# The rope part of the latent attention scores on 64 rows, two key blocks on the two halves of the array

**Profile.** One profiled execution on the slowest core, in us unless ns is written; L12 is line 12 of the kernel. 1 busy time (PEld: TensorE's weight loads), 2 busy tenths in 40 slices (PEclk: granted clock), 3 DMA queues, 4 the chain that ended last, 5 costly groups with the idle time before them and its releaser, 6 DMA issues.

```text
span 4398.3 us, 76033 instructions; the slowest of 8 cores (4325.9 to 4398.3 us)
## 1 busy us (share of the span) xinstructions
PE 4135.6 (94%) x28176; PEld 2454.3 (56%) x28328; DVE 1883.8 (43%) x3752; ACT 1413.8 (32%) x2844; POOL 161.3 (4%) x262
## 2 busy tenths in 40 slices
PE   6998978699999998999999999999999999999998
PEld 4785545456566664555455555555555555555554
DVE  3455434322233332466124761258612476134752
ACT  3354434341212222455013440134301343013330
POOL 0100000000000000000000000000000000000000
PEclk9999989899999999999999999999999999999999
DMA  8565999777766446796576555765557655575554
GB/s 223 166 170 74 112 127 133 99 127 95 104 106 101 97 103 198 209 219 201 190 244 200 187 187 205 234 199 188 193 181 234 199 187 193 181 243 199 187 170 172
DMA packets 188827, 751.86 MB, mean 171 GB/s; under 512 B 23300, under 2 KB 44260, under 8 KB 180372
## 3 DMA queue, kind: packets, MB, share of 16 engines
q1 hardware_dynamic: 156948, 552.97, 38.4%
q0 software_dynamic: 31520, 194.01, 27.1%
HBM read 838.16 MB, written 136.86 MB: 222 GB/s over the span
## 4 chain that ended last, share of the span: by engine, by line
PE 84%; DMA 8%; DVE 2%; issue 2%; another core or an unknown queue 2%; ACT 1%; SPq 0%; DVEq 0%; ACTq 0%; POOL 0%; POOLq 0%
PE wide L901 77%; PE bank L901 7%; DMA wd<-w_dn_bf 3%; DMA w<-w_gate_bf 2%; DMA w<-w_up_bf 2%; DMA MOs<-os 1%; DVE x L1329 1%; DMA x<-xT 1%; DMA wl<-w_lat 1%; ACT pt L1222 0%; PE tbank L1029 0%; DVE vh L1332 0%; DVE kh L1332 0%; ACT L1175 0%
## 5 line engine op out<-in xcount | busy, mean ns | idle before, releaser
L901 PE MATMUL wide<-h,w 128*128 128x410 bf16 (+2 forms) x10653 | 1931.8, 339 | 25.5 <-DMA w<-w_gate_bf 13.5
L901 PEld LDWEIGHTS wide<-h,w 128*128 128x128 bf16 x10672 | 1030.2, 98 | 888.1 <-issue 40.9
L901 PE MATMUL wide<-hid,wd 128*128 128x410 bf16 x3440 | 612.3, 339 | 26.3 <-DMA wd<-w_dn_bf 26.3
L1329 DVE SCALAR_TENSOR_TENSOR ac<-u,vecs_sb,ac 128x410 f32<-128x410 f32 (+1 forms) x860 | 552.6, 643 | 48.7 <-ACT ac L1299 2.5
L901 PEld LDWEIGHTS wide<-hid,wd 128*128 128x128 bf16 x3440 | 336.0, 98 | 301.7 <-issue 40.0
L1299 ACT ACTIVATE ac<-u,vecs_sb 128x410 f32<-128x410 f32 (+1 forms) x430 | 313.7, 729 | 454.1 <-DVE u L1326 335.9
L1326 DVE TENSOR_TENSOR u<-wide,rs 128x410 f32<-128x410 f32 (+3 forms) x516 | 255.7, 510 | 214.3 <-PE wide L901 195.7
L1218 ACT ACTIVATE pt<-wide 128x1024 bf16<-128x1024 f32 x224 | 229.2, 1023 | 299.2 <-PE wide L901 284.9
L1326 DVE TENSOR_TENSOR x<-wide,x 128x410 f32<-128x410 f32 x160 | 93.6, 585 | 503.2 <-PE wide L901 503.2
L1326 DVE TENSOR_TENSOR tm<-wide,sg 128x410 f32<-128x410 f32 x160 | 92.8, 584 | 408.0 <-PE wide L901 403.9
L1271 ACT ACTIVATE sg<-wide,vecs_sb 128x410 bf16<-128x410 f32 x156 | 93.9, 603 | 473.0 <-PE wide L901 472.8
(11 more groups left out here) (215 smaller groups left out, 3355.7 us busy)
## 6 DMA issues: line engine op xcount, KB each, us to landing
w<-w_up_bf SPq DMA_DIRECT2D x430, 512.0 KB, 4.2
w<-w_gate_bf SPq DMA_DIRECT2D x160, 512.0 KB, 4.5
wd<-w_dn_bf SPq DMA_DIRECT2D x80, 704.0 KB, 4.8
wd<-w_dn_bf SPq DMA_DIRECT2D x80, 672.0 KB, 6.2
w_up_bf<-w_up POOLq DMA_DIRECT2D x43, 1024.0 KB, 18.0
w<-w_out_bf SPq DMA_DIRECT2D x80, 512.0 KB, 4.1
x<-xT SPq DMA_DIRECT2D x16, 2048.0 KB, 11.7
w<-w_omla_bf SPq DMA_DIRECT2D x80, 256.0 KB, 5.0
```

The costliest lines, as they stand in the source:

```text
L901: return pe.matmul(out, lhsT=lhsT, rhs=rhs, start=start, stop=stop, **kw)
L1329: return ve.scalar_tensor_tensor(out=out, in0=in0, scalar=scalar, in1=in1, op0=op0, op1=op1)
```

**Timings so far.**

| | us |
|---|---|
| time, median of 3 (lowest to highest) | 4390.03 (4375.99 to 4393.06) |
| profiled execution: its own time | 4399.84 |
| profiled execution: span of the slowest core (core 4) | 4398.3 |
| spans of the eight cores | 4325.9 to 4398.3 |
| PE busy | 4135.6 (94%) |
| DVE busy | 1883.8 (43%) |
| ACT busy | 1413.8 (32%) |

**Task.**

```python
def rope(x, cos, sin):
    half = x.shape[-1] // 2
    x1, x2 = xf[..., :half], xf[..., half:]
    return jnp.concatenate([x1 * cos - x2 * sin, x2 * cos + x1 * sin], axis=-1).astype(x.dtype)
...
    q_nope, q_pe = q[..., :QK_NOPE_DIM], q[..., QK_NOPE_DIM:]     # 128, 64
    k_nope, v = kv[..., :QK_NOPE_DIM], kv[..., QK_NOPE_DIM:]
...
    q_pe = rope(q_pe, cos[:, None, :], sin[:, None, :])       # per-head rotary query
    k_pe = rope(k_pe_raw, cos, sin)                           # single rotary key shared by heads
...
        s = (jnp.einsum('bqhd,bkhd->bhqk', qn, k_nope).astype(jnp.float32)
             + jnp.einsum('bqhr,bkr->bhqk', qp, k_pe).astype(jnp.float32)) * scale
        s = jnp.where(kpos[None, :] <= qpos[:, None], s, -jnp.inf)
        p = jax.nn.softmax(s, axis=-1).astype(v.dtype)
        return jnp.einsum('bhqk,bkhd->bqhd', p, v)
```

**Modification.** Each query's rope halves are first multiplied by cos and sin into a new tile `qt`, then added by a matmul with a 0/1 matrix `foldb` ("qf"), which leaves the sum on both halves of the partitions; ScalarE evicts it into `q2`. The fold is issued at the head of the unit after the one that made the query. In a score step both nope matmuls come first, and then the two rope matmuls, each with 64 rows: key block 0 on rows 0 to 63, key block 1 on rows 64 to 127. The tile `qt` takes the place of the third stage-3 weight buffer, so its load moves from head 4 to head 7.

```diff
         def q_unit(rope, c0, n):
+            fold_last()
             qn_bank[h] = P.bank(ring, banks)
-            add("q", h=h, rope=rope, c0=c0, n=n, bank=qn_bank[h], norm=lat_norm[(15, 0)])
+            s = add("q", h=h, rope=rope, c0=c0, n=n, bank=qn_bank[h], norm=lat_norm[(15, 0)], qt=nth("qt") if rope else None, qt_free=qf_banks[-2] if rope and len(qf_banks) > 1 else None)
+            if rope:
+                to_fold.append(s)
+
+        def fold_last():
+            if to_fold:
+                s = to_fold.pop(0)
+                qn_bank[h] = P.bank(ring, banks)
+                add("qf", h=h, q=s, c0=s.c0, n=s.n, bank=qn_bank[h])
+                qf_banks.append(qn_bank[h])
...
         def v_unit(tg):
+            fold_last()
...
-            for n in range(3, NW3):
+            for n in range(2, NW3):
                 w3[(0,) + WORDER[n]] = w3_load(0, *WORDER[n], head=(v_bank[7], qn_bank[7]))
...
-            loads.setdefault(30, []).append(lambda h=h: w3.update({(0,) + WORDER[h - 2]: w3_load(0, *WORDER[h - 2], head=(v_bank[h], qn_bank[h]))}))
+            if h < 4:
+                loads.setdefault(30, []).append(lambda h=h: w3.update({(0,) + WORDER[h - 2]: w3_load(0, *WORDER[h - 2], head=(v_bank[h], qn_bank[h]))}))
...
+            elif kind == "qf":
+                W.wait_ge(bank_free[s.q.bank[0]], s.q.bank[1] + 1)
+                b = open_bank(s.bank)
+                mm(bank[b][:, 0:s.n], foldb[:], qt2[s.q.qt % 2][:, 0:s.n], True, True).then_inc(bank_full[b], 1)
             elif kind == "s":
...
-                for (kb, j, off) in s.parts:
-                    ap = wide[s.i % 2][:, 512 * j + off:512 * j + 512]
-                    cl = slice(s.c0 + off, s.c0 + 512)
-                    qn, qp = [qF[:, r, cl] if s.what == "flex" else q2[:, 2 * (s.h % 2) + r, cl] for r in range(2)]
-                    mm(ap, kh[s.h % 2][:, kb * 128:kb * 128 + 128], qn, True, False)
-                    i = mm(ap, kpe[:, kb * 128:kb * 128 + 128], qp, False, True)
+                for rope in range(2):
+                    for (kb, j, off) in s.parts:
+                        ap = wide[s.i % 2][:, 512 * j + off:512 * j + 512]
+                        cl = slice(s.c0 + off, s.c0 + 512)
+                        q = qF[:, rope, cl] if s.what == "flex" else q2[:, 2 * (s.h % 2) + rope, cl]
+                        if rope:
+                            i = mm(ap, kpe[64 * j:64 * j + 64, kb * 128:kb * 128 + 128], q[64 * j:64 * j + 64, :], False, True)
+                        else:
+                            i = mm(ap, kh[s.h % 2][:, kb * 128:kb * 128 + 128], q, True, False)
                 i.then_inc(s_full, 1)
...
+            elif kind == "qf":
+                b, k = s.bank
+                W.wait_ge(bank_full[b], k + 1)
+                copy(q2[:, 2 * (s.h % 2) + 1, s.c0:s.c0 + s.n], bank[b][:, 0:s.n]).then_inc(bank_free[b], 1)
...
-                    tt(q2[:, 2 * (s.h % 2) + 1, c], bank[b][:, 0:s.n], csq[:, c], ALU.mult).then_inc(bank_free[b], 1)
+                    if s.qt >= 2:
+                        W.wait_ge(bank_full[s.qt_free[0]], s.qt_free[1] + 1)
+                    tt(qt2[s.qt % 2][:, 0:s.n], bank[b][:, 0:s.n], csq[:, c], ALU.mult).then_inc(bank_free[b], 1)
```

More of the change, by code:

```diff
@@ L218, in make_plan @@
     head_end = {}
+    qf_banks = []
     def head_units(h, ring, banks):
-        units = []
+        units, to_fold = [], []
         def k_unit(tg):
@@ L647, in build_program @@
     Ow = wide[2][:].rearrange("p (s c) -> p s c", c=256)
+    TOP_ = 212832
     cn = Space(0, 3136)
@@ L655, in build_program @@
     htail = cn("htail", [128, 16, 2], BF16)
+    foldb = Space(TOP_ - 256, TOP_)("foldb", [128, 128], BF16)
     A, B, C, D_, E_, F_, G = 3136, 19552, 35936, 44128, 60544, 76928, 151072
@@ L694, in build_program @@
     os2 = [s2("os%d" % i, [128, 512], BF16) for i in range(NOS)]
+    qt2 = Space(G + 8192, G + 12288)
+    qt2 = [qt2("qt%d" % i, [128, 512], BF16) for i in range(2)]
     zr2 = [s2("zr%d" % i, [128, 4], F32) for i in range(2)]
@@ L906, in open_bank @@
             return b
-        W.wait_ge(ones_set, 1)
+        W.wait_ge(ones_set, 2)
         W.wait_ge(c_in, 32)
@@ L999, in tensor_program @@
                     mm(ap, kh[s.h % 2][:, kb * 128:kb * 128 + 128], q2[:, 2 * (s.h % 2), 0:2], True, False)
-                    i = mm(ap, kpe[:, kb * 128:kb * 128 + 128], q2[:, 2 * (s.h % 2) + 1, 0:2], False, True)
+                    i = mm(ap, kpe[0:64, kb * 128:kb * 128 + 128], q2[0:64, 2 * (s.h % 2) + 1, 0:2], False, True)
                 i.then_inc(s_full, 1)
@@ L1335, in vector_program @@
         W.wait_ge(c_in, 32)
+        copy(foldb[:], fold[:]).then_inc(ones_set, 1)
         W.wait_ge(c_cast, 32)
```

**Effect.** Slower: a run takes 0.69% more time than it did.

The changed kernel takes 4421.82 us as the plain median of its six runs, where the kernel before took 4390.03 in its first three. In some runs of every kernel the chip grants the cores of one die a lower clock and the time is longer; the ratios, and the times given from here on, leave such runs out, which makes 4418.05 us of the 4421.82. The ratio is 1.0069, with a 95% interval of 1.0049 to 1.0089: 0.7% slower, about 30 us.

What follows compares the result with a forecast made beforehand. TensorE was taken to bound the latent attention stage (563 of 670 us busy), so nothing hides its waits. -55 + 7 + 59 = +11 us beside 4390 us; likeliest 4402 us, range 4365 to 4455 us.

Steps and rivals of the forecast that it cites:

- the sum: Latent attention stage: -55 us at score steps, +7 us fold matmuls, +59 us waits at folds, together +11 us.
- One matmul start saved a score step: Score steps: side-by-side rope matmuls save one 0.216 us start; 48 us over 224 full steps, about 7 over 64 diagonal.
- costs as much as it saves: Score steps: no overlap, or changing to halves eats the saving; only additions stay, 4456 us; no chance of its own given.
- TensorE stands at each fold: Folds: eviction behind ScalarE's exp; TensorE waits 28 x 1.8 + 7 x 1.3 = 59 us, plus 7 us of matmuls.
- The long waits stay or shift: Attention stage: casts keep the DMA engines full, so TensorE's long waits of some 27 us remain or move; 20 us either way.

Runs made afterwards that it cites:

- fold and halo step mended: Changed kernel with the fold as a unit of its own and the halo step's 24 nope matmuls ahead of its 24 rope matmuls: 1.0018 of before (0.9988 to 1.0047).

**Why the prediction missed.**

The kernel became 0.7% slower, and this is the main cause: what the change adds costs TensorE about 90 us, 57 at the folds and 33 in the halo step, and what it was to save in the score steps is lost again where TensorE changes between 128 and 64 rows. The whole of it shows where the stage has no other limit: with 13 weight casts moved out of it, the kernel before took 4349 us and the changed one 4438, 89 us more. In the measured pair only 30 us of it are seen, because the slower stage no longer waits for its own output stores (25 to 62 us of VectorE's time a core before, none after).

The prediction was 4402 us, likeliest within 0.5%, from 55 us saved, 7 us of fold matmuls and 59 us of waits. The time lies in its range, but the likeliest outcome, no change beyond 0.5%, did not come: the sum said 0.3% slower, and the measured 0.7% is clear of the measurement. Step by step:

- **One matmul start saved a score step, 48 + 7 us: wrong, and the step that failed most.** The two 64-row matmuls do run side by side (0.39 us busy for both, 0.59 for two on the whole array), but going to halves costs 0.10 us and going back another 0.10, against the 0.216 us saved. A full step took 0.85 us after 0.87, and the diagonal steps, counted as 7 us saved, cost 4 us more. With the halves alone put into the kernel before, the time was 0.9997 of before (0.9952 to 1.0041). The prediction had this only as its rival ("costs as much as it saves") and put nothing for it into the sum. The Trainium skill, TensorEngine Tiling (Array Packing), Key Properties, states both that tiles work in parallel and that changing the tiling mode drains the engine. The traces agree with the first, and the 0.10 us at each change fits the second; but the weight load that runs ahead of its matmul elsewhere does not at a change, it takes 0.10 us too, and no run tells the two apart.
- **The halo step: not in the sum.** This step makes the scores of the two halo queries with 48 matmuls of 2 columns, and changes between whole array and halves at each. It took 5.28 us a head instead of 1.20, 33 us in all. The diff gives this step 64 rows like the others, but the sum had no price for a change of mode, so the step looked free. With its 24 whole-array matmuls ahead of its 24 half-array ones it took 1.36 us.
- **TensorE stands at each fold, 59 us and 7 us of matmuls: right in mechanism and nearly in size.** The fold's eviction on ScalarE stands behind the exp of the score step, and TensorE waits for it to reopen the bank. A wide fold costs 1.88 us from its start to the next matmul, predicted 1.8 + 0.22; the 28 wide ones make 53 us. A narrow fold costs 0.6 us, predicted 1.3: the exps ahead of it were the short ones of a diagonal step, and TensorE was at transposes while they ran. Together 57 us came where 66 were expected. The waits alone are 44 us; with a score step put between the fold and the next use of its bank they were 12.
- **The long waits stay or shift, 20 us either way: wrong in size; they went altogether.** VectorE's waits for output stores were 25 to 62 us a core before and none on any core after. That hid 40 to 60 us of the loss. Moving the weight load alone, as the change does, left them (11 to 48 us a core), and taking the additions out of the changed kernel again brought them back (13 to 29 us on all eight cores, at 1.0018 of before). With 13 fewer casts in the stage they were gone from the kernel before too, and it was 0.8% faster. So they come from the casts' traffic, and they shrink as TensorE gets more of its own to do and to wait for in a head: TensorE's waits of over 10 us were 40 us in the mean of the cores before, 18 with the fold moved and the halo step grouped, 12 with the fold moved alone, and none in the changed kernel. By what path the pace acts on a single store is not shown: with fold and halo step mended the median landing was 11.0 to 14.3 us a core, near the changed kernel's 9.0 to 13.6, and still stores were waited for.
- The forecast of +11 us stood within 20 us of the measured +30 by luck, because errors cancelled: 55 us not saved and 33 us of the halo step on one side, 40 to 60 us of vanished store waits and 9 us less at the folds on the other.

What stays open: how much of a gain in TensorE's work comes back as store waits in the kernel as it is. With the fold's wait reduced by 32 us the ratio was 1.0063 (1.0015 to 1.0112) beside 1.0069, too wide an interval to say; the attention stage alone ended 20 us sooner. The kernel with fold and halo step mended was not run with fewer casts, so whether the change can gain anything where no store is waited for is open. And the mode change was priced only for 128 rows against 64.

**What to carry to other kernels.**

Running two 64-row matmuls side by side brings nothing when each pair stands alone between two changes of the array's mode (whole array or halves): here one pair of 512 columns saved 0.216 us and its two changes cost 0.20. By these figures, as an estimate, several pairs between two changes would pay; no run here tried it. Look for every matmul whose row count the change alters, small ones above all, and group them by mode. A new eviction in a ring of one bank belongs a step away from the next use of that bank, and behind nothing long on its engine. And where a stage also waits for congested DMA, price a change against a version with that wait taken away, or the wait will hide what the change costs.

**What the runs showed of the hardware that was not expected.**

- At a change between 128 and 64 rows the weight load of the next matmul starts with that matmul, where it otherwise starts with the one ahead (0.22 us sooner between 512-column matmuls).
- Each change between whole-array matmuls and 64-row matmuls cost 0.10 us between 512-column matmuls, and with 2-column matmuls the start interval went from 0.025 to 0.11 us, so about 0.085 us a change.
- 2-column matmuls of 64 rows in a run of one mode start as close as those of 128 rows: 24 in about 0.6 us.
- A 128 KB store landed in 17.6 us (median) while the cast queue took 73% of the DMA engines' time, in 11.2 us in the slower stage at 68%, and in 4.5 to 7.1 us at 44 to 53%. The share alone doesn't set it: at 71 to 74%, with fold and halo step mended, the medians of the cores were 11.0 to 14.3 us.
